# Two-layer decoder step on eight cores: the second layer's weights take over the first layer's SBUF slots one by one

### What is the reference?

```python
# layer A: gated linear attention
u = rmsnorm(h, a_norm)
q, k, v, gate, g_low = split(u @ a_w_in, [512, 512, 2048, 2048, 16])
log_a = log_sigmoid(g_low @ a_w_gate2 + a_b_gate) / 16
o, state = gla_recurrence(q * 128**-0.5, k, v, log_a, state0)   # state = exp(b) * state + k^T v, by chunks
h = h + (rmsnorm(o, a_out_norm) * silu(gate)) @ a_w_out
# shared keys and values
k, v = rope(rmsnorm(rmsnorm(h, kv_norm) @ w_k, k_norm)), rmsnorm(h, kv_norm) @ w_v
# layer B: attention over the 128 positions before and self, with a learned sink per head
q, gate = split(rmsnorm(h, b_norm) @ b_w_in, [2048, 2048])
o = attend(rope(rmsnorm(q, b_q_norm)), k, v, sinks)
h = h + (o * silu(gate)) @ b_w_out
```

### What was edited?

`Wa_in`, one tile before, becomes five (`WaQ`, `WaK`, `WaV`, `WaG`, `WaL`), and layer B's weights are laid over them: `Wkv` over `WaQ`, two quarters of the query weights over `WaK` and the start of `WaV`, and so on. They are loaded in four batches:

- batch 1 (24 chunks of 256 KB: `Wkv` and half of the query weights) in layer A's last two slots, cast by GpSimd alone; staging in two x tiles that are free and in `lzA`;
- batch 2 (8 chunks of 512 KB: the rest of the query weights) by ScalarE and VectorE after the sample's gates, ahead of the sample's output on VectorE, with three staging tiles;
- batch 3 (16 chunks of 512 KB: the gate weights) with five staging tiles, half after slot -1 of layer B and half within slot 0;
- batch 4 (16 chunks: the output weights) with three staging tiles, half after slot 0 and half within slot 1.

Layer B's constants are loaded behind its first h1 block. GpSimd's last four casts of the state are gone. The 16 chunks of layer A's output weights, which GpSimd and ScalarE cast 11 and 5 of, are shared 8 and 8.

```diff
-    Wa_in = R.tile("Wa_in", [8, 5136], BF16)
+    WaQ = R.tile("WaQ", [8, 512], BF16)
+    WaK = R.tile("WaK", [8, 512], BF16)
+    WaV = R.tile("WaV", [8, 2048], BF16)
+    WaG = R.tile("WaG", [8, 2048], BF16)
+    WaL = R.tile("WaL", [8, 16], BF16)
...
-    Wb_in = RB.tile("Wb_in", [8, 4096], BF16)
-    Wb_out = RB.tile("Wb_out", [16, 1024], BF16)
     at_wkv = RB.at
     Wkv = RB.tile("Wkv", [8, 512], BF16)
+    at_wq = RB.at
+    WbQ0 = RB.tile("WbQ0", [8, 512], BF16)
+    WbQ1 = RB.tile("WbQ1", [8, 512], BF16)
+    WbQ23 = RB.tile("WbQ23", [8, 1024], BF16)
+    WbG = RB.tile("WbG", [8, 2048], BF16)
+    Wb_out = RB.tile("Wb_out", [16, 1024], BF16)
+    WbQ = [(WbQ0, 0), (WbQ1, 0), (WbQ23, 0), (WbQ23, 512)]
...
+    chunks_1 = (w_chunks(wkv, 8, [(0, 512, Wkv, 0)], gkv, 8)
+                + w_chunks(b_w_in, 8, [(0, 512, WbQ0, 0), (512, 512, WbQ1, 0)], gb, 8))
+    chunks_2 = w_chunks(b_w_in, 8, [(1024, 1024, WbQ23, 0)], gb, 8)
+    chunks_3 = w_chunks(b_w_in, 8, [(2048, 1024, WbG, 0), (3072, 1024, WbG, 1024)], gb, 8)
+    chunks_4 = w_chunks(b_w_out, 16, [(0, 1024, Wb_out, 0)], None, 1)
...
-    act_o = [n for n in range(NCO) if n % 3 == 1]
-    pool_o = [n for n in range(NCO) if n % 3 != 1]
-    NCB = len(chunks_b)
-    assert NCP % 2 == 0 and NCB % 2 == 0
-    stg_b = tB.xt
+    act_o = [n for n in range(NCO) if n % 2 == 1]
+    pool_o = [n for n in range(NCO) if n % 2 == 0]
...
+    xf = [tA.xt[(NA + 1) % 5], tA.xt[(NA + 2) % 5]]
+    stg_1 = [xf[0][:, 0:512], xf[0][:, 512:1024], xf[1][:, 0:512], xf[1][:, 512:1024], view(tA.at_lz, "stgL", 512)[:, :]]
+    stg_2 = [xf[0], xf[1], view(tA.at_lz, "stgM")]
+    stg_3 = [view(tB.at_PT, "stgP0"), view(tB.at_PT + 4096, "stgP1"), view(tB.at_og, "stgO"), view(tB.at_og + 4096, "stgOT"),
+             view(tB.at_QT, "stgQT")]
+    stg_4 = [stg_3[3], view(tB.at_sg, "stgSG"), tB.xt[4]]
...
+            if j == 1 and g < 2:
+                pe.wait_ge(stg_done_pool, P0 + 16 + 8 * g)
+            if j == 1 and g == 2:
+                pe.wait_ge(stg_done_act, A0 + 4)
+                pe.wait_ge(stg_done_dve, D0 + 4)
+            proj(t.uT, WbQ[g][0], WbQ[g][1], 3 - g % 2, bq_ps)
...
+            if j == 1 and g % 2 == 0:
+                pe.wait_ge(stg_done_act, A0 + 8 + 2 * g)
+                pe.wait_ge(stg_done_dve, D0 + 8 + 2 * g)
+            proj(t.uT, WbG, g * 512, 3 - g % 2, bg_ps)
...
+            if part == 0 and j == 1 and half == 0:
+                pe.wait_ge(stg_done_act, A0 + 20)
+                pe.wait_ge(stg_done_dve, D0 + 20)
...
+            if e_of(m) == 0:
+                cast_out(act_o[4])
...
+            if e_of(m) == 0:
+                cast_out(act_o[5])
...
+            if e_of(m) == 0:
+                cast_out(act_o[6])
+                cast_out(act_o[7])
...
+        dve.wait_ge(v_ps, 4 * NF)
+        for n in range(0, 8, 2):
+            cast(chunks_2[n], plan_2[n], stg_2, stg_done_dve)
         out_s(t, 0)
         out_s(t, 1)
...
+            if f == 1:
+                w_gate(8, 16)
+            if f == 2:
+                w_out(8, 16)
...
-        dve.wait_ge(d_bconst, 16 * 10)
-        for n in range(0, NCB, 2):
-            cast(chunks_b[n], plan_b[n], stg_b, stg_done_dve)
+        h0(tB, 0, tB.xt[0])
+        dve.wait_ge(d_bconst, 16 * 8)
+
+        def w_gate(lo, hi):
+            dve.wait_ge(g_ps, 4 * NMAIN + 4)
+            for n in range(lo, hi, 2):
+                cast(chunks_3[n], plan_3[n], stg_3, stg_done_dve)
+
+        def w_out(lo, hi):
+            dve.wait_ge(out_ps, 2 * NMAIN + 2)
+            for n in range(lo, hi, 2):
+                cast(chunks_4[n], plan_4[n], stg_4, stg_done_dve)
+
         dve.wait_ge(b_init_pool, 5)
         dve.wait_ge(b_init_act, 2)
-        h0(tB, 0, tB.xt[0])
-        for m in range(-1, NB + 1):
+        slot_b(-1)
+        w_gate(0, 8)
+        slot_b(0)
+        w_out(0, 8)
+        for m in range(1, NB + 1):
             slot_b(m)
...
-        for n in range(4 * NMAIN):
+        for n in range(4 * (NMAIN - 1)):
             p = n // 4
             if n % 4 == 3 and p < NPAIR:
                 x_pair(p)
             s_bf(n)
+        pool.wait_ge(d_gain, 16 * 2)
+        for n in range(24):
+            _, dst, cols, gain = chunks_1[n]
+            k, count, sm = plan_1[n]
+            if n == 0:
+                pool.wait_ge(q_ps, NF)
+            if n == 8:
+                pool.wait_ge(k_ps, NA)
+            if n == 16:
+                pool.wait_ge(v_ps, 4 * NF)
+            pool.wait_ge(stg_in[sm], count)
+            pool.tensor_scalar(out=dst, in0=stg_1[k], scalar1=gain, scalar2=None, op0=ALU.mult).then_inc(stg_done_pool, 1)
         pool.wait_ge(so_s, 4 * NMAIN + 4)
-        pool.wait_ge(Sbf_s, 4 + 4 * NMAIN)
+        pool.wait_ge(Sbf_s, 4 * NMAIN)
+        pool.wait_ge(stg_done_pool, P0 + 24)
...
+        def load_3(n):
+
+            if n >= 5 and (n - 5) % 2 == 0:
+                sp.wait_ge(stg_done_dve, D0 + 4 + (n - 5) // 2 + 1)
+            elif n >= 5:
+                sp.wait_ge(stg_done_act, A0 + 4 + (n - 5) // 2 + 1)
+            k, _, sm = plan_3[n]
+            sp.dma_start(out=stg_3[k][:, :], in_=chunks_3[n][0]).then_inc(stg_in[sm], 16)
+
+        def load_4(n):
+
+            if n < 3:
+                sp.wait_ge(stg_done_dve, D0 + 12)
+                sp.wait_ge(stg_done_act, A0 + 12)
+            elif (n - 3) % 2 == 0:
+                sp.wait_ge(stg_done_dve, D0 + 12 + (n - 3) // 2 + 1)
+            else:
+                sp.wait_ge(stg_done_act, A0 + 12 + (n - 3) // 2 + 1)
+            k, _, sm = plan_4[n]
+            sp.dma_start(out=stg_4[k][:, :], in_=chunks_4[n][0]).then_inc(stg_in[sm], 16)
...
+        def load_1(n):
+
+            if n < 5:
+                if n in (0, 2):
+                    sp.wait_ge(ho_st[(NA + 1 + n // 2) % 5], 16 * h_stores(NA - 4 + n // 2))
+                if n == 4:
+                    sp.wait_ge(qt_s, NF)
+                    sp.wait_ge(bl_ps, NF)
+            else:
+                sp.wait_ge(stg_done_pool, P0 + n - 4)
+            k, _, sm = plan_1[n]
+            sp.dma_start(out=stg_1[k], in_=chunks_1[n][0]).then_inc(stg_in[sm], 16)
+
+        def load_2(n):
+            if n < 3:
+                sp.wait_ge(stg_done_pool, P0 + 24)
+            elif (n - 3) % 2 == 0:
+                sp.wait_ge(stg_done_dve, D0 + (n - 3) // 2 + 1)
+            else:
+                sp.wait_ge(stg_done_act, A0 + (n - 3) // 2 + 1)
+            k, _, sm = plan_2[n]
+            sp.dma_start(out=stg_2[k][:, :], in_=chunks_2[n][0]).then_inc(stg_in[sm], 16)
...
+            if m == NA - 1:
+                for n in range(12):
+                    load_1(n)
+            if m == NA:
+                for n in range(12, 24):
+                    load_1(n)
+                for n in range(3):
+                    load_2(n)
...
+        for n in range(3, 8):
+            load_2(n)
...
+        load_h(0)
+        for dst, src in ((GK, gk_d), (GQ, gq_d), (SINKS, sinks_d), (valid, valid_d)):
+            sp.dma_start(out=dst[:, :], in_=src).then_inc(d_bconst, 16)
+        sp.dma_start(out=LU[:, :, :], in_=LU_d.rearrange("p (a b) -> p a b", a=2)).then_inc(d_bconst, 16)
+        sp.dma_start(out=ES2[:, :], in_=sinks2_d).then_inc(d_bconst, 16)
+        sp.dma_start(out=tB.COS[:, :, :], in_=cos_d).then_inc(d_bconst, 16)
+        sp.dma_start(out=tB.SIN[:, :, :], in_=sin_d).then_inc(d_bconst, 16)
...
-        for j in range(5):
+        for j in range(1, 3):
             load_h(j)
+        for n in range(16):
+            load_3(n)
+        load_h(3)
+        for n in range(16):
+            load_4(n)
+        sp.wait_ge(stg_done_dve, D0 + 20)
+        sp.wait_ge(stg_done_act, A0 + 20)
+        load_h(4)
```

More of the change, by code:

```diff
@@ L121, in build_program @@
     CMK = R.tile("CMK", [TS], BF16)
+    gkv = R.tile("gkv", [8], F32)
+    gb = R.tile("gb", [8], F32)
     hs = R.tile("hs", [1024], F32)
@@ L133, in common @@
         t.sig = [R.tile(f"sig{tag}{n}", [512], F32) for n in range(nsig)]
+        t.at_og = R.at
         t.og = R.tile("og" + tag, [2048], BF16)
@@ L162, in tiles_a @@
         t.uT = [R.tile(f"uTA{n}", [8, 128], BF16) for n in range(2)]
+        t.at_lz = R.at
         t.lz = R.tile("lzA", [512], F32)
@@ L211, in build_program @@
     SL = RP.tile("SL", [128], BF16)
-    P.junk = Wa_in[:, 7, 4096:5120]
+    P.junk = WaG[:, 7, 1024:2048]
     RM = Region(nc, at_uT)
@@ L277, in tiles_b @@
         t.qr = R.tile("qr" + tag, [2048], BF16)
+        t.at_QT = R.at
         t.QT = R.tile("QT" + tag, [16, 128], BF16)
+        t.at_sg = R.at
         t.sgate = [R.tile(f"sgate{tag}{n}", [2048], BF16) for n in range(nb)]
@@ L291, in build_program @@
     tQ = Tiles()
-    RQ = Region(nc, after_persist)
+    RQ = Region(nc, at_wq)
     tQ.Vst = RQ.tile("Vst", [NSEQ, 256], F32)
@@ L300, in build_program @@
     tQ.ones = RQ.tile("onesQ", [64], BF16)
-    assert RQ.at <= after_persist + 65536
+    assert RQ.at <= at_wq + 65536
     RQ = Region(nc, at_kd)
@@ L444, in build_program @@
```

(113 more changed lines are left out.)

14 lines of the change are left out of this document (removed).

### What did one profiled run look like?

How to read it: one execution, slowest core, us unless ns; L and a number is a source line. 1 busy time by engine, 2 the same in 40 slices (tenths; PEclk the granted TensorE clock), 3 DMA queues, 4 the chain that set the end, 5 groups by cost and what they waited for, 6 DMA issues and landing times.

```text
span 2732.6 us, 55893 instructions; the slowest of 8 cores (2702.8 to 2732.6 us)
## 1 busy us (share of the span) xinstructions
PE 2374.2 (87%) x14956; PEld 1146.0 (42%) x15227; DVE 1697.5 (62%) x3241; ACT 1596.5 (58%) x3463; POOL 1086.9 (40%) x1448
## 2 busy tenths in 40 slices
PE   5999779999999999999960388888888888888888
PEld 2443334444444444444430134444444444444444
DVE  5764445555555555565532277777777777777775
ACT  5642445555555555555533366666666666766664
POOL 2442522222222222222200255666666566565663
PEclk9788889999999999999995699999999999999998
DMA  8620411112221112122119400000000000000011
GB/s 274 210 91 16 158 73 62 67 62 72 75 68 63 62 63 66 63 66 73 61 43 306 155 17 32 30 28 31 32 30 27 32 32 32 32 32 32 17 59 53
DMA packets 69089, 191.27 MB, mean 70 GB/s; under 512 B 10529, under 2 KB 15137, under 8 KB 68722
## 3 DMA queue, kind: packets, MB, share of 16 engines
q1 hardware_dynamic: 68786, 187.68, 20.8%
HBM read 135.09 MB, written 56.62 MB: 70 GB/s over the span
## 4 chain that ended last, share of the span: by engine, by line
PE 49%; DVE 15%; issue 12%; ACT 11%; DMA 6%; POOL 5%; DVEq 1%; ACTq 1%; SPq 0%; POOLq 0%; another core or an unknown queue 0%
PE bank L577 21%; PE bank L823 7%; PE bank L1083 4%; PE bank L634 2%; ACT PT L1606 2%; DVE PT L2079 2%; DVE ssqB L2048 2%; DMA xtB<-b_w_in 2%; PE bank L623 1%; DVE sgateB L2067 1%; DMA Ss<-state_s 1%; ACT junkB L1530 1%; DVE qm1B L2056 1%; DVE onrmB L2095 1%; PE bank L797 1%
## 5 line engine op out<-in xcount | busy, mean ns | idle before, releaser
L577 PE MATMUL bank<-Wa_in,uTA 128*128 128x512 bf16 x2572 | 607.8, 380 | 10.2 <-DVE Ss L1862 2.8
L577 PE MATMUL bank<-Wb_in,uTB 128*128 128x512 bf16 x2047 | 489.0, 381 | 23.3 <-issue 10.3
L2259 POOL CAST Sbf<-S 128x512 bf16<-128x512 f32 x132 | 80.9, 614 | 783.8 <-DVE S L1831 783.8
L577 PEld LDWEIGHTS bank<-Wa_in,uTA 128*128 128x128 bf16 x2640 | 248.3, 98 | 302.1 <-issue 29.2
L1606 ACT ACTIVATE PT<-bank 128x512 bf16<-128x512 f32 x512 | 276.3, 592 | 109.9 <-PE bank L1032 105.2
L577 PEld LDWEIGHTS bank<-Wb_in,uTB 128*128 128x128 bf16 x2112 | 187.4, 98 | 257.6 <-issue 71.7
L1083 PE MATMUL bank<-Wb_out,ogTB 128*128 128x512 bf16 x960 | 234.4, 380 | 45.5 <-DVE recB L2091 28.5
L823 PE MATMUL bank<-Wa_out,ogTA 128*128 128x512 bf16 x1008 | 249.1, 382 | 2.5
L2079 DVE TENSOR_TENSOR PT<-PT,LU 128x1024 bf16<-128x1024 bf16 x256 | 192.4, 751 | 92.5 <-ACT PT L1606 91.2
L2365 POOL TENSOR_TENSOR ogB<-onrmB,sgateB 128x256 bf16<-128x256 f32 x256 | 191.6, 748 | 109.2 <-DVE onrmB L2095 106.1
L1838 DVE TENSOR_TENSOR sgateA<-bank,sigA 128x512 f32<-128x512 f32 x136 | 93.8, 689 | 172.1 <-ACT sigA L1397 171.7
(11 more groups left out here) (264 smaller groups left out, 4761.3 us busy)
## 6 DMA issues: line engine op xcount, KB each, us to landing
xtA<-x_main SPq DMA_DIRECT2D x33, 512.0 KB, 5.9
h1s<-xtA SPq DMA_DIRECT2D x33, 512.0 KB, 3.5
xtB<-h1s SPq DMA_DIRECT2D x33, 512.0 KB, 3.4
stg<-a_w_in SPq DMA_DIRECT2D x32, 512.0 KB, 7.8
Ss<-state_s SPq DMA_DIRECT2D x64, 256.0 KB, 6.0
st_s<-Ss SPq DMA_DIRECT2D x64, 256.0 KB, 2.7
xtB<-b_w_in SPq DMA_DIRECT2D x32, 512.0 KB, 7.3
y_main<-xtB SPq DMA_DIRECT2D x32, 512.0 KB, 2.7
```

The source lines that it names most:

```text
L577: mm = pe.matmul(bank[bankn][:, :], lhsT=t_uT[:, k, :], rhs=W[:, k, c0:c0 + 512], start=k == 0, stop=k == 7)
```

### How long did it take before?

| what | before |
|---|---|
| time, median of 3 (us) | 2713.76 (2712.28 to 2763.75) |
| time of the profiled execution (us) | 2734.45 |
| span of its slowest core (us) | 2732.6 |
| PE busy (matmul) | 2374.2 us, 87% |
| DVE, ACT, POOL busy | 62%, 58%, 40% |
| mean granted TensorE clock, median of die 0 and die 1 | 0.950, 0.963 |
| HBM over the span | 70 GB/s |

### What was predicted before the run?

Between the layers the kernel was taken as bound by loading layer B's weights; TensorE regains 88 us, stops give back 44 with some 7 overlapped, net about 51 us, so 2663 us, range 2630 to 2696.

### Did it help?

Faster: a run takes 0.86% less time than it did.

| what | before | changed |
|---|---|---|
| time, median of all executions (us) | 2713.32 | 2689.93 |
| time, median without the slower executions (us) | 2712.88 | 2688.13 |
| ratio, without the slower executions | 1 | 0.9914 (95% interval 0.9895 to 0.9934) |
| time of the profiled execution (us) | 2734.45 | 2691.72 |
| span of its slowest core (us) | 2732.6 | 2690.2 |

The change makes the kernel 0.9% faster: 23.4 us by the first row, 24.8 us by the second. The forecast was 51 us. In some executions the cores of one die have a lower granted clock and take longer (2917.01 us is one of the changed kernel's four, and in the profiled execution of the kernel before it was cores 0 to 3), so from here on times are medians without these, 2688.1 us for the changed kernel, and traces are compared on core 7 (2702.8 us against 2677.5 us, 25.3 us).

A forecast was written before the change was run, and what follows sets the result against it.

The forecast's parts named there:

- the hole between the layers: Between layers A and B: of TensorE's 108 us idle, nearly all goes, except 6.8 us from first h1 load to TensorE.
- the constants: At layer B's start: its constants, now loaded on the path, cost about 8 us.
- four half batches in program order: Layer B's blocks 0 to 2: ring refills stop VectorE and ScalarE about 44 us, some 7 us of it overlapped.
- TensorE would run these blocks at its old pace: Layer B's first blocks: the prediction has no term for TensorE's products taking longer there.
- the casts of the second batch: End of layer A: the last ones stand ahead of the sample's output on VectorE and add about 4 us.
- the new split of layer A's output weights: Layer A's output-weight casts: counted as zero, though it can move the start of the state loads either way.
- The other side: All 40 late casts: rings run one chunk per trip, three in flight, costing 97 us; time about 2723 us.

### Why was the prediction wrong: a gain twice the measured one?

The main cause of the measured outcome: the hole of 104 us between the layers shrank to 8, which is worth 96 us, but 50 us came back in the first three blocks of layer B, most of it because VectorE and ScalarE stood in program order for staging tiles to be fetched again. With every cast kept and only the repeated fetches left out, the kernel took 2653.6 us instead of 2688.1, and TensorE's four stops fell from 43.4 to 11.6 us. Of the 46 us left, 9 went at the beginning of layer A and 9 at its end.

- That the hole between the layers would go but for layer B's start: right. It was counted at 108 us on the slowest core; on core 7, which is used here, it is 104 us. The start after it took 7.8 us of idle time against the 6.8 us forecast, the constants 5.1 us against 8. (108 less 7, 4 and 8 is 89 and not the 88 that the forecast went on with; it changes nothing.)
- That four half batches in program order would stop both engines, some 8 us each for the gates and 14 us each for the outputs, 44 in all with 7 overlapped: right in its mechanism and in the number of trips, one and two per half batch. The size, 5.5 and 12.5, 11.7 and 13.7 us, 43.4 in all, is near it partly by luck: the six trips took 3.3 to 6.8 us and 28.3 in all, not 7.3 each, and the casts and the other work of both engines around them, which the forecast had at next to nothing, made up the rest. Some 4 us of waits stood at these places before, so the stops cost 40 more, where 37 were forecast.
- That TensorE would run these blocks at its old pace, for the forecast has no term for it: wrong by some 6 us. The same 308 products kept it busy for 58.1 us instead of 51.9, at a mean granted clock of 0.71 instead of 0.84. With the constants, 4 us more than before, this makes up the 50 us.
- That the casts of the second batch, ahead of the sample's output on VectorE, cost 4 us at the end of layer A: they cost 9. The load of each of three staging tiles waits for a cast, and the fourth cast of VectorE began at 1415.4 us, 14.7 us after its first. With the first addition put ahead of the third cast the kernel took 2686.0 us, 2.1 less, and layer B's first load came only 2.0 us earlier, because it then waited for stores that the issuing engine reaches behind the batch's last load.
- That the new split of layer A's output weights counts as zero, either way: this is the step that failed, a term put at nothing. With the old split alone put back the kernel took 2677.9 us, 10.3 us less than the changed kernel and 35 less than the kernel before. GpSimd takes 2.84 us for a cast and ScalarE 1.15 us, but ScalarE takes its casts in its program order: its fifth came 11.2 us after the fourth, and by the new split the later loads of the ring of three stood behind it. Behind the last of these stood the cache copies and the loads of the first state, for which TensorE waited 22.2 us instead of 14.2.
- The other side, one chunk per trip in all 40 late casts, did not come: the stops were 43 us and not 97.

The sum, on core 7: 104 less 7.8, less 9 at layer A's end, less 4 more for the constants gives 83 us back where 88 were forecast; the stops and the clock take 46 where 37 were forecast; the old split would have kept another 9. That is the 51 us forecast less 5, 9 and 9, or 28, and 25.3 measured; the steady blocks after it took 2.1 us more.

What the profile does not settle is what a deeper ring or casts by another engine would bring beside the first blocks; that was not tried. What was tried is the opposite: all 16 MB taken back ahead of the first block, with a ring of five and nothing else in the two engines' programs, took 2692.9 us, 20 us less than the kernel before. So most of the gain is there with only the 10 MB in the last slots of layer A; the gates and outputs beside the first blocks are worth about 5 us as they are, which the runs hardly resolve.

### What carries over to other kernels?

A load that is moved beside compute still has to be taken up by engines that work in program order: count, for each batch, the chunks beyond the ring's depth, and charge a full trip from issue to landing for each turn of the ring, and the casts beside it, on every engine that shares it. Before a cast is moved from a slow engine to a faster one, look at what stands ahead of it in the faster one's program and at what the issuing queue holds behind that chunk's load. A share of work that a diff moves in passing is a term of the sum as much as the change's title.

### What did the runs show of the hardware?

Four loads of 256 KB that follow eight copies from DRAM to DRAM of 496 KB on the same queue were taken up some 36 us after their issue, whenever that was: from the first issue to GpSimd's first cast, which waited for the load, 309.4 to 345.1 us before and 317.3 to 353.7 us after, where the median to landing of such loads is 4.5 to 4.9 us on the same core.

GpSimd's multiplication by a column of scalars with a cast took 1.56 us for 128x512 where its plain cast of the same shape, with the same types, takes 0.61 us; the 24 chunks of batch 1 took 37.5 us and ended 3.7 us before GpSimd's next work came due.
